# A hybrid short-convolution and S5 block on eight cores: nine u units, some glu units and the small products at other places in the stream

## The chip, the cores and the metric

One Trainium2 chip, all 8 of its cores. Each core computes 64 of the 512 tokens and reads all the weights itself. The metric is the device time of the slowest core, in microseconds (us).

## The reference, cut to what matters

```python
h = rms_norm(x, norm_pre_g)                                  # x (1, 512, 2048)
proj = h @ w_in                                              # w_in (2048, 6144)
b_gate, c_gate, v, z_conv = split(proj[..., :4096], 4)       # 1024 columns each
u, z_ssm = split(proj[..., 4096:], 2)
y_conv = b_gate * causal_dwconv(c_gate * v, conv_w, conv_b) * silu(z_conv)
y_ssm = s5_branch(u, ...)                                    # scan in time, gelu, halfGLU with w_glu (1024, 1024)
y_ssm = y_ssm * silu(z_ssm)
y = x + rms_norm(concat(y_conv, y_ssm) @ w_out, norm_post_g) # w_out (2048, 2048)
```

The S5 branch has 64 groups of 64 complex states. Its state at a token depends on u of all tokens before it, so u is needed for all 512 tokens of the window, everything else only for a core's own 64.

## The kernel before, in words

**The stream of units.** All weights come as 136 units of 128 x 1024 float32 (512 KB), in one order that both SyncE, which issues the loads, and TensorE follow: `unit_of` (line 66) gives the name of each. Units c, v, b, zc and zs are 16 each (one k tile of 128 rows of w_in for the core's own 64 tokens; c and v carry the halo tokens as well, L1082 and L1086, the others are L1035). Sixteen u units hold the columns of u, for the whole window: u0.0 to u0.3 are the first quarter of u's columns, and so on to u3.3. They are done in 48 products (32 with w_hi, 16 with w_lo, L1050) in four steps. The last are 8 glu units (g) and 32 units of w_out (out), the first 16 of these with mix_top (the convolution's half), the last 16 with mix_low. `U_AT` and `G_AT` (lines 54 and 55) say at which places u and g units stand; the others fill the rest in their order. A tick is a step of a u unit or another unit whole.

**Buffers.** Nine ring buffers w_raw hold arriving units; unit i waits in SyncE's queue until the unit nine places back is through TensorE (`FREE_AT`, line 85). Eleven further buffers lie over hx, the window's activations, and open four at a time behind u3.0, u3.1 and so on. All loads are in one queue, in order.

**The u units' two parts.** ScalarE rounds a unit's weights to w_hi (L563, `rounded`, called "hi" in its list; three buffers), VectorE makes the remainder w_lo (L812, `remainder`, "lo"). A u unit begins when its w_hi is there.

**The small products.** `_JOBS` (line 115) lists the jobs that TensorE does between units: (tick after which it runs, what, which, slot). Four slots are four PSUM banks; a job waits until the bank's last content has been read. They are bT (the input matrix b turned), sums and rows (the norms), uT (the core's own u turned), lam (four a quarter: GpSimd's table of powers turned, L1170), v (the earlier tokens' part, L1182), bu (L1108; it takes all the slots' banks, and these come free when VectorE has read them, `bu_taken`), y (L1191), turn (a chunk of own tokens turned, L1153) and halo (L1158).

**The lists of the other engines.** `DVE_ORDER` (line 138) and `ACT_ORDER` (line 153) are the lists of VectorE and ScalarE: each does its steps strictly in that order and waits at each for what it needs. VectorE's `quarter` (L843) cuts a quarter of the S5 branch into pieces 0 to 7: 0 and 1 need v_sb, 3 needs bu, 5 is the scan (L890), 6 has L894 and L896, 7 ends the state, which y needs. "q" 0 to 3 (`input_matrix`) ends in c_nat, which ScalarE's c_pad (L666, "cpad") needs. ScalarE's "gelu" 0 covers the first three quarters of y, "gelu" 1 the last; glu unit g0 waits for the first, g6 for the second. GpSimd makes the tables of the four quarters in turn; for quarter r + 1 it waits at L504 until the last lam transposes of quarter r are made.

**The end.** y of quarter 3, gelu, g6 and g7, chunk g turned, sigmoid, mix_low, then sixteen out units, then the post norm and the stores.

Of the kernel before, what the change touches and what calls it, by code (L numbers as in the profile page):

```python
# [98 lines left out]
def done(i):  # L99
# [16 lines left out]
    (19, "bT", 0, 0), (19, "bT", 1, 1), (21, "sums", 0, 0), (22, "bT", 2, 1), (22, "bT", 3, 0), (25, "rows", 0, 1),  # L116
    (29, "uT", 0, 0), (38, "halo", 0, 1), (38, "turn", "c", 0), (45, "lam", (0, 0), 2), (45, "lam", (0, 1), 1),
    (45, "lam", (0, 2), 0), (46, "lam", (0, 3), 2), (49, "v", (0, 0), 1), (49, "v", (0, 1), 0), (53, "bu", 0, -1),
    (61, "lam", (1, 0), 0), (61, "lam", (1, 1), 1), (61, "lam", (1, 2), 2), (62, "lam", (1, 3), 0),
    (67, "v", (1, 0), 1), (67, "v", (1, 1), 2), (67, "y", 0, 0), (67, "uT", 1, 3), (67, "halo", 1, 1),  # L120
# [9 lines left out]
for _after, _what, _which, _slot in _JOBS:  # L130
# [8 lines left out]
    ("own", 0), ("rest", 0), ("sum", 0), ("lo", 0), ("own", 1), ("rest", 1), ("sum", 1), ("rest", 2), ("own", 2),  # L139
    ("sum", 2), ("lo", 1), ("own", 3), ("rest", 3), ("sum", 3), ("rest", 4), ("own", 4), ("rest", 5), ("sum", 4),  # L140
    ("lo", 2), ("own", 5), ("sum", 5), ("rest", 6), ("own", 6), ("rest", 7), ("sum", 6), ("own", 7), ("sum", 7),
    ("lo", 3), ("norms", 0), ("zero", 0), ("q", 0), ("lo", 4), ("rows", 0), ("q", 1), ("q", 2), ("q", 3), ("lo", 5),
    ("lo", 6), ("lo", 7), ("piece", (0, 0)), ("piece", (0, 1)), ("piece", (0, 2)), ("piece", (0, 3)),
# [1 line left out]
    ("halo", 1), ("piece", (1, 1)), ("piece", (1, 2)), ("lo", 9), ("turn", "v"), ("y", 0), ("lo", 10),
    ("piece", (1, 3)), ("piece", (1, 4)), ("piece", (1, 5)), ("turn", "b"), ("piece", (1, 6)), ("piece", (1, 7)),
    ("y", 1), ("lo", 11), ("turn", "zc"), ("piece", (2, 0)), ("lo", 12), ("piece", (2, 1)), ("piece", (2, 2)),
    ("piece", (2, 3)), ("lo", 13), ("piece", (2, 4)), ("piece", (2, 5)), ("piece", (2, 6)), ("piece", (2, 7)),
# [1141 lines left out]
```

## Time and profile before

| | |
|---|---|
| time, median of 3 runs | 292.83 us (292.55 to 295.05) |
| profiled execution, span of its slowest core (core 2) | 286.8 us |
| that execution's spans, all cores | 280.6 to 286.8 us |
| TensorE busy | 256.2 us (89%) |
| VectorE, ScalarE, GpSimd busy | 159.2, 85.6, 153.9 us |
| read from HBM | 77.78 MB, 85.4% of 16 DMA engines' time |
| mean granted TensorE clock, core 2 | 0.990 |

The profiled execution's own time outside the span is not recorded; the span is 6.0 us below the median of the runs.

How to read it: PE is TensorE, DVE VectorE, ACT ScalarE, POOL GpSimd, SP SyncE. In a timeline a row is start us, length us, engine, line and operation, the program's names (out<-in), the number of instructions merged and, in brackets, how long the engine had been idle and what released it. In the view by stretches a row is the stretch and its length, then the busy time of PE, PEld (weight loads), DVE, ACT and POOL, each with its instructions, the granted clock, the share of the DMA engines and GB/s. In a list of waits the columns are the us in total, how often, and the longest. Numbers behind a name in the order of a program (w_raw_53) are buffers.

### The profile page before, as it was taken

Reading aid. Unit: us, or ns where it says so; the run is one execution under the profiler, and the core shown is the slowest. Engines: PE = TensorE matmul, PEld = TensorE weight load, DVE = VectorE, ACT = ScalarE, POOL = GpSimd, SP = SyncE. Lnnn points to the kernel's source line nnn. Section 1 sums busy time; section 2 is a strip of 40 time slices with the busy share of each in tenths; the row PEclk is TensorE's granted clock in tenths of the full one; section 3 lists DMA queues with packets and bytes.
Section 4 is the critical chain, followed back from the end, with each engine's and each line's share of the span. In section 5 each row is a group of like instructions: output and inputs, shape, how many; then the busy total and the mean of one; then the engine's idle time right before and its main releaser. Section 6 shows DMA issues by size and latency. Waiting matters only on the chain.

```text
span 286.8 us, 5492 instructions; the slowest of 8 cores (280.6 to 286.8 us)
## 1 busy us (share of the span) xinstructions
PE 256.2 (89%) x2168; PEld 158.6 (55%) x2168; DVE 159.2 (56%) x262; ACT 85.6 (30%) x140; POOL 153.9 (54%) x325
## 2 busy tenths in 40 slices
PE   0799799999999999999998898999999999898670
PEld 0377475865944947568644832855989844232110
DVE  0677686793010399669952995306994149920004
...
GB/s 157 297 330 330 317 344 346 274 259 170 286 136 313 142 189 297 132 301 258 246 267 306 321 188 317 332 329 329 351 246 298 327 349 286 368 331 326 322 182 73
DMA packets 21962, 78.66 MB, mean 274 GB/s; under 512 B 2608, under 2 KB 2736, under 8 KB 21936
## 3 DMA queue, kind: packets, MB, share of 16 engines
q1 hardware_dynamic: 21488, 77.87, 85.4%
...
HBM read 77.78 MB, written 0.52 MB: 273 GB/s over the span
## 4 chain that ended last, share of the span: by engine, by line
PE 62%; DMA 25%; DVE 7%; ACT 2%; issue 2%; DVEq 0%; SPq 0%; ACTq 0%
PE psum L1050 29%; DMA w_raw<-weights 18%; PE psum L1035 10%; PE psum L1082 9%; DMA b_nat<-b_in 7%; PE psum L1086 5%; PE psum L1182 2%; PE psum L1170 2%; DVE prod L856 1%; DVE halves L858 1%; DVE state L890 1%; PE psum L1108 1%; ACT w_hi L563 1%; PE psum L1153 1%; PE psum L1147 1%
## 5 line engine op out<-in xcount | busy, mean ns | idle before, releaser
L1050 PEld LDWEIGHTS psum<-w_hi,hx 128*128 128x128 f32 x512 | 63.3, 193 | 13.1 <-issue 7.5
L1050 PE MATMUL psum<-w_hi,hx 128*128 128x256 f32 x512 | 67.1, 288 | 3.4 <-ACT w_hi L563 3.4
L1082 PE MATMUL psum<-w_raw,h_own 128*32 128x512 f32 x256 | 42.1, 612 | 9.1 <-DMA w_raw<-weights 9.1
L812 DVE TENSOR_TENSOR w_lo<-w_raw,w_hi 128x1024 fp32r<-128x1024 f32 x16 | 20.8, 1306 | 48.4 <-ACT w_hi L563 48.3
L1035 PE MATMUL psum<-w_raw,h_own 128*64 128x512 f32 x192 | 44.3, 600 | 1.4 <-DMA w_raw<-weights 1.4
L1050 PE MATMUL psum<-w_lo,hx 128*128 128x256 f32 x256 | 33.8, 284 | 0.0
L1050 PEld LDWEIGHTS psum<-w_lo,hx 128*128 128x128 f32 x256 | 32.0, 192 | 0.1
L1086 PE MATMUL psum<-w_raw,h_halo 128*32 128x512 f32 x128 | 32.0, 607 | 0.0
L856 DVE TENSOR_TENSOR prod<-v_sb,b_nat 128x512 f32<-128x512 f32 x16 | 18.6, 1204 | 16.8 <-ACT v_sb L636 14.5
L563 ACT ACTIVATE w_hi<-w_raw 128x1024 fp32r<-128x1024 f32 x16 | 16.9, 1056 | 36.2 <-DMA w_raw<-weights 36.2
L1035 PEld LDWEIGHTS psum<-w_raw,h_own 128*64 128x64 f32 x192 | 12.5, 136 | 25.6 <-issue 20.6
L1035 PE MATMUL psum<-w_raw,mix_low 128*64 128x512 f32 x64 | 16.2, 609 | 5.5 <-DMA w_raw<-weights 4.1
L1082 PEld LDWEIGHTS psum<-w_raw,h_own 128*32 128x32 f32 x256 | 9.0, 110 | 21.3 <-issue 11.3
L628 ACT ACTIVATE lam_t<-psum 128x512 f32<-128x512 f32 x16 | 8.6, 598 | 28.2 <-PE psum L1170 28.1
L430 POOL TENSOR_SCALAR prep<-prep 128x32 f32<-128x32 f32 x27 | 14.2, 525 | 2.3
L1035 PE MATMUL psum<-w_raw,mix_top 128*64 128x512 f32 x64 | 15.4, 601 | 0.0
L1086 PEld LDWEIGHTS psum<-w_raw,h_halo 128*32 128x32 f32 x128 | 7.6, 112 | 12.2 <-issue 12.2
L742 DVE SCALAR_TENSOR_TENSOR hx<-xs,par,hx 128x512 fp32r<-128x512 f32 x16 | 11.5, 757 | 5.1 <-ACT hx L547 5.1
L424 POOL TENSOR_TENSOR cross<-turn 128x16 f32<-128x16 f32 (+5 forms) x24 | 14.1, 587 | 0.0
L423 POOL TENSOR_TENSOR turn<-turn 128x16 f32<-128x16 f32 (+5 forms) x24 | 14.0, 584 | 0.0
L1035 PEld LDWEIGHTS psum<-w_raw,mix_low 128*64 128x64 f32 x64 | 3.8, 135 | 17.8 <-DMA w_raw<-weights 13.9
L547 ACT ACTIVATE hx<-xs,par 128x512 fp32r<-128x512 f32 x16 | 10.7, 713 | 6.6 <-DMA xs<-window 6.6
...
## 6 DMA issues: line engine op xcount, KB each, us to landing
w_raw<-weights SPq DMA_DIRECT2D x136, 512.0 KB, 10.2
...
```

The costliest lines, as they stand in the source:

```text
L423: tt(dst, src, on_both(by[:, 0, :], m), mult)
L424: link(tt(cross[:, :, :, 0:m], src, on_both(by[:, 1, :], m), mult))
L430: return pool.tensor_scalar(out_, in_, s1, None, op0)
L547: act.activation(hx[:, k, 0, :], xs[:, k, :], ACT.Copy, scale=col("g_pre", k)).then_inc(h_hi_ready, 1)
L563: act.activation(w_hi[n % HI][:, :], w_raw[BUFFER[i]][:, :], ACT.Copy).then_inc(w_hi_ready, 1)
L742: return dve.scalar_tensor_tensor(out=out_, in0=in0, scalar=scalar, in1=in1, op0=op0, op1=op1)
L812: tt(w_lo[BUFFER[i]][:, :], w_raw[BUFFER[i]][:, :], w_hi[n % HI][:, :].bitcast(F32), sub).then_inc(w_lo_ready, 1)
L856: ins = tt(prod[:, :, :, half, :], v_sb[:, half, :, :, :], by, mult)
L1035: ins = pe.matmul(psum[h * OWN:(h + 1) * OWN, bank, :], left, raw[:, h * N:(h + 1) * N], start=first, stop=last)
L1050: ins = pe.matmul(psum[:, U_BANK + t // 2, t % 2 * UN:(t % 2 + 1) * UN], hx[:, k, h_part, t * P:(t + 1) * P], (lo if w_part else hi)[:, c ...
L1082: pe.matmul(psum[at:at + QTOK, bank, :], h_own[:, k, q * QTOK:(q + 1) * QTOK], raw[:, h * N:(h + 1) * N], start=k == 0, stop=k == KT - 1)
L1086: ins = pe.matmul(psum[at:at + QTOK, HALO_BANK[n], :], h_halo[:, k, :], raw[:, h * N:(h + 1) * N], start=k < 2, stop=k >= KT - 2)
```

## The change

Nothing is computed otherwise. Nine of the sixteen u units move: 8 to 7, 18 to 20, 23 to 21, 38 to 39, 52 to 55, 63 to 66, 88 to 86, 91 to 90 (and with them the units between), and six glu units go one or two places forward. Since the host lays the weights in the order of `unit_of`, the loads move with the units. The jobs get other ticks and in some cases other slots, and the two lists follow.

```diff
-U_AT = (1, 5, 8, 13, 18, 23, 31, 38, 47, 52, 63, 77, 88, 91, 92, 93)
-G_AT = (103, 104, 105, 106, 107, 108, 116, 117)
+U_AT = (1, 5, 7, 13, 20, 21, 31, 39, 47, 55, 66, 77, 86, 90, 92, 93)
+G_AT = (101, 102, 103, 105, 106, 108, 115, 116)
...
 _JOBS = [
...
-    (67, "turn", "v", 2), (91, "bu", 1, -1), (94, "lam", (2, 0), 0), (94, "lam", (2, 1), 1), (94, "lam", (2, 2), 2),
-    (94, "lam", (2, 3), 3), (94, "turn", "b", 0), (107, "y", 1, 1), (109, "turn", "zc", 2), (119, "v", (2, 0), 3),
+    (76, "uT", 1, 3), (91, "bu", 1, -1), (94, "lam", (2, 0), 0), (95, "turn", "b", 3), (96, "lam", (2, 1), 1),
+    (97, "lam", (2, 2), 2), (101, "lam", (2, 3), 3), (104, "y", 1, 1), (109, "turn", "zc", 2), (117, "v", (2, 0), 3),
...
```

Of the other jobs, bT (2 and 3) go from tick 22 to 24, bu of quarter 0 from 53 to 59, of quarter 2 from 123 to 127, of quarter 3 from 147 to 152, turn zs from 145 to 147, y of quarter 3 from 161 to 160.

TensorE at u1.0 and u1.1 (w_hi_68 with the first w_lo, and w_hi_69), before:

```order
L1163 MATMUL psum<-par,u_own 128x64 x2
L1050 MATMUL psum<-w_hi_68,hx 128x256 x32
L1050 MATMUL psum<-w_lo_58,hx 128x256 x16
L1082 MATMUL psum<-w_raw_50,h_own 32x512 x4
L1086 MATMUL psum<-w_raw_50,h_halo 32x512 x2
L1082 MATMUL psum<-w_raw_51,h_own 32x512 x4
L1086 MATMUL psum<-w_raw_51,h_halo 32x512 x2
L1082 MATMUL psum<-w_raw_52,h_own 32x512 x4
L1086 MATMUL psum<-w_raw_52,h_halo 32x512 x2
L1082 MATMUL psum<-w_raw_53,h_own 32x512 x4
L1086 MATMUL psum<-w_raw_53,h_halo 32x512 x2
L1050 MATMUL psum<-w_hi_69,hx 128x256 x12
```

The same place of TensorE's stream, now:

```order
L1163 MATMUL psum<-par,u_own 128x64 x2
L1082 MATMUL psum<-w_raw_49,h_own 32x512 x4
L1086 MATMUL psum<-w_raw_49,h_halo 32x512 x2
L1082 MATMUL psum<-w_raw_50,h_own 32x512 x4
L1086 MATMUL psum<-w_raw_50,h_halo 32x512 x2
L1050 MATMUL psum<-w_hi_68,hx 128x256 x32
L1050 MATMUL psum<-w_lo_60,hx 128x256 x16
L1050 MATMUL psum<-w_hi_69,hx 128x256 x24
L1158 MATMUL psum<-par,halo_c 128x4 x4
```

Four c and v units stood between the two u units; now two stand ahead of the first and the second follows at once.

TensorE from the end of unit 61 to u2.2 (w_hi_68), with bu of quarter 1 (L1108), the lam transposes of quarter 2 (L1170) and chunk b turned (L1153), before:

```order
L1108 MATMUL psum<-u_turned,b_all 128x64 x16
L1035 MATMUL psum<-w_raw_57,h_own 64x512 x2
L1050 MATMUL psum<-w_hi_68,hx 128x256 x24
L1170 MATMUL psum<-par,lam 128x128 x16
L1153 MATMUL psum<-par,tokens_146 128x128 x4
L1050 MATMUL psum<-w_hi_68,hx 128x256 x8
L1050 MATMUL psum<-w_lo_58,hx 128x256 x16
```

The same place, now:

```order
L1108 MATMUL psum<-u_turned,b_all 128x64 x16
L1035 MATMUL psum<-w_raw_57,h_own 64x512 x2
L1035 MATMUL psum<-w_raw_49,h_own 64x512 x2
L1035 MATMUL psum<-w_raw_50,h_own 64x512 x2
L1170 MATMUL psum<-par,lam 128x128 x4
L1035 MATMUL psum<-w_raw_51,h_own 64x512 x2
L1153 MATMUL psum<-par,tokens_146 128x128 x4
L1050 MATMUL psum<-w_hi_68,hx 128x256 x12
L1170 MATMUL psum<-par,lam 128x128 x4
L1050 MATMUL psum<-w_hi_68,hx 128x256 x12
L1170 MATMUL psum<-par,lam 128x128 x4
```

Three plain units moved ahead of u2.2, and the four groups of lam transposes, which stood in a row in its middle, are spread from two units ahead of it to two units behind it.

VectorE at pieces 3 to 5 of quarter 1 (L878 is the first to read bu, L890 the scan, L812 with w_hi_68 is w_lo of u2.2), before:

```order
L742 SCALAR_TENSOR_TENSOR mix_top<-cv,par,mix_top 128x64 x16
L742 SCALAR_TENSOR_TENSOR y<-u_turned,par,psum 128x64 x2
L812 TENSOR_TENSOR w_lo_58<-w_raw_49,w_hi_68 128x1024
L878 TENSOR_TENSOR state<-psum,turn_107 128x4x2x64
L879 TENSOR_TENSOR by_sin<-psum,turn_107 128x4x2x64
```

The same place of its list, now:

```order
L742 SCALAR_TENSOR_TENSOR mix_top<-cv,par,mix_top 128x64 x16
L878 TENSOR_TENSOR state<-psum,turn_107 128x4x2x64
L879 TENSOR_TENSOR by_sin<-psum,turn_107 128x4x2x64
L878 TENSOR_TENSOR state<-psum,turn_107 128x4x2x64
L879 TENSOR_TENSOR by_sin<-psum,turn_107 128x4x2x64
L883 TENSOR_TENSOR state<-state,by_sin 128x512
L884 TENSOR_TENSOR state<-state,by_sin 128x512
L885 TENSOR_TENSOR state<-state,prev 128x16
L812 TENSOR_TENSOR w_lo_61<-w_raw_52,w_hi_68 128x1024
L890 SCALAR_TENSOR_TENSOR state<-decay,state 128x512 x2
```

The w_lo of u2.2 went from ahead of the reading of bu to behind pieces 3 and 4; y of quarter 0 went further forward.

## Rows read from the trace of the kernel before

**Rows 1.** Busy time by stretches, core 2.

```profile
core 2 of [0, 1, 2, 3, 4, 5, 6, 7], span 286.8 us
...
60.00:140.00 80.00, 80.00 (x771) 52.01 (x762) 44.98 (x51) 19.46 (x33) 76.10 (x138) 1.00 0.74 227
140.00:165.00 25.00, 22.88 (x181) 16.24 (x180) 16.40 (x41) 3.81 (x6) 20.06 (x56) 1.00 0.96 289
165.00:181.00 16.00, 13.99 (x95) 4.65 (x93) 11.14 (x9) 3.63 (x6) 13.79 (x24) 1.00 0.87 263
...
205.00:215.00 10.00, 10.00 (x77) 8.48 (x76) 9.83 (x15) 2.10 (x2) 0.00 (x0) 1.00 0.86 281
215.00:260.00 45.00, 42.27 (x379) 24.28 (x379) 23.91 (x42) 8.73 (x14) 0.00 (x0) 1.00 1.00 326
```

**Rows 2.** Timeline of TensorE: bT behind b_pad, u1.0, four units, u1.1.

```profile
43.82 1.07 PE L1147 MATMUL psum<-par,b_pad 128*128 128x128 f32 x8 [0.69 <-ACT b_pad L656]
...
61.12 4.10 PE L1050 MATMUL psum<-w_hi,hx 128*128 128x256 f32 x32
...
67.07 1.06 PE L1082 MATMUL psum<-w_raw,h_own 128*32 128x512 f32 x8
...
72.38 1.70 PE L1050 MATMUL psum<-w_hi,hx 128*128 128x256 f32 x12
```

**Rows 3.** Timeline of TensorE: bu of quarter 3, six mix_low units, the last unit.

```profile
236.54 1.12 PE L1108 MATMUL psum<-u_turned,b_all 32*128 32x64 f32 x32 [0.59 <-DVE z_gate L953]
...
258.69 5.37 PE L1035 MATMUL psum<-w_raw,mix_low 128*64 128x512 f32 x24 [1.25 <-DVE mix_low L959]
...
278.00 1.08 PE L1035 MATMUL psum<-w_raw,mix_low 128*64 128x512 f32 x4 [0.18 <-DMA w_raw<-weights]
```

**Rows 4.** The load's line, the one issue at 170.1: unit 77.

```profile
L380 SPq DMA_DIRECT2D w_raw<-weights x1: 680/680/680, 170.1 to 170.1; - x1
...
DMA to landing us min/median/max: 9.8/9.8/9.8
```

**Rows 5.** Waits of TensorE, 140 to 205.

```profile
PE psum L1050 <- ACT w_hi L563: 1.6, 2, 1.0
PE psum L1035 <- DMA w_raw<-weights: 1.4, 3, 0.7
PE psum L1170 <- issue: 1.2, 1, 1.2
PE psum L1108 <- ACT lam_t L628: 0.5, 1, 0.5
```

**Rows 6.** Timeline of ScalarE at w_hi of u2.2, and of VectorE, quarters 1 and 3.

```profile
154.97 1.06 ACT L563 ACTIVATE w_hi<-w_raw 128x1024 fp32r<-128x1024 f32 x1 [4.62 <-DMA w_raw<-weights]
...
157.79 0.68 DVE L878 TENSOR_TENSOR state<-psum,turn 128x512 f32<-128x512 f32 x1
...
159.58 0.68 DVE L879 TENSOR_TENSOR by_sin<-psum,turn 128x512 f32<-128x512 f32 x1
...
164.82 4.58 DVE L894 TENSOR_TENSOR by_sin<-state,turn 128x512 f32<-128x512 f32 x2
...
240.18 0.69 DVE L878 TENSOR_TENSOR state<-psum,turn 128x512 f32<-128x512 f32 x1
...
246.62 1.29 DVE L894 TENSOR_TENSOR by_sin<-state,turn 128x512 f32<-128x512 f32 x2
```

**Rows 7.** The issue of the 21st load; timeline of VectorE and ScalarE at the input matrix.

```profile
L380 SPq DMA_DIRECT2D w_raw<-weights x1: 327/327/327, 46.8 to 46.8; - x1
...
DMA to landing us min/median/max: 8.7/8.7/8.7
...
55.87 0.27 DVE L761 TENSOR_TENSOR prep<-prep,par 128x32 f32<-128x32 f32 x1
...
65.68 1.23 DVE L812 TENSOR_TENSOR w_lo<-w_raw,w_hi 128x1024 fp32r<-128x1024 f32 x1
...
65.79 1.34 ACT L666 ACTIVATE c_all<-c_nat,par 128x512 f32<-128x512 f32 x2 [1.44 <-DVE c_nat L776]
```

More of the change, by code:

```diff
@@ L115 @@
 _JOBS = [
[L116 to L120, printed above, removed]
-    (67, "turn", "v", 2), (91, "bu", 1, -1), (94, "lam", (2, 0), 0), (94, "lam", (2, 1), 1), (94, "lam", (2, 2), 2),
[4 rows of a table removed]
+    (19, "bT", 0, 0), (19, "bT", 1, 1), (21, "sums", 0, 0), (24, "bT", 2, 1), (24, "bT", 3, 0), (25, "rows", 0, 1),
+    (29, "uT", 0, 0), (37, "halo", 0, 2), (38, "turn", "c", 0), (45, "lam", (0, 0), 2), (45, "lam", (0, 1), 1),
+    (45, "lam", (0, 2), 0), (46, "lam", (0, 3), 2), (49, "v", (0, 0), 1), (49, "v", (0, 1), 0), (59, "bu", 0, -1),
+    (61, "lam", (1, 0), 0), (62, "lam", (1, 1), 1), (62, "lam", (1, 2), 2), (63, "lam", (1, 3), 2),
[6 rows of a table added]
     (166, "turn", "g", 1),
@@ L138 @@
 DVE_ORDER = (
[L139 to L143, printed above, removed]
@@ L144 @@
-    ("piece", (0, 4)), ("piece", (0, 5)), ("piece", (0, 6)), ("piece", (0, 7)), ("lo", 8), ("piece", (1, 0)),
[L145 to L148, printed above, removed]
@@ L149 @@
-    ("lo", 14), ("lo", 15), ("y", 2), ("u", 3), ("piece", (3, 0)), ("turn", "zs"), ("piece", (3, 1)),
-    ("piece", (3, 2)), ("piece", (3, 3)), ("piece", (3, 4)), ("piece", (3, 5)), ("piece", (3, 6)),
-    ("piece", (3, 7)), ("y", 3), ("gated", 0), ("turn", "g"), ("half", 0),
+    ("own", 0), ("rest", 0), ("sum", 0), ("lo", 0), ("own", 1), ("rest", 1), ("sum", 1), ("rest", 2), ("rest", 3),
+    ("lo", 1), ("own", 2), ("own", 3), ("sum", 2), ("sum", 3), ("rest", 4), ("own", 4), ("sum", 4), ("rest", 5),
@@ new lines @@
+    ("lo", 2), ("own", 5), ("own", 6), ("sum", 5), ("rest", 6), ("rest", 7), ("sum", 6), ("own", 7), ("sum", 7),
+    ("lo", 3), ("norms", 0), ("zero", 0), ("q", 0), ("lo", 4), ("q", 1), ("q", 2), ("q", 3), ("rows", 0), ("lo", 5),
+    ("lo", 6), ("piece", (0, 0)), ("piece", (0, 1)), ("piece", (0, 2)), ("lo", 7), ("piece", (0, 3)),
+    ("piece", (0, 4)), ("piece", (0, 5)), ("piece", (0, 6)), ("piece", (0, 7)), ("lo", 8), ("piece", (1, 0)),
+    ("halo", 1), ("y", 0), ("piece", (1, 1)), ("piece", (1, 2)), ("lo", 9), ("turn", "v"), ("piece", (1, 3)),
@@ L152 @@
+    ("y", 3), ("gated", 0), ("turn", "g"), ("half", 0),
 )
 ACT_ORDER = (
[L154 to L157 removed]
@@ L158 @@
[L158 to L162 removed]
+    ("round", 0), ("square", 0), ("hi", 0), ("round", 1), ("round", 2), ("square", 1), ("square", 2), ("hi", 1),
@@ new lines @@
+    ("round", 3), ("square", 3), ("round", 4), ("square", 4), ("hi", 2), ("round", 5), ("square", 5), ("round", 6),
+    ("round", 7), ("angles", 0), ("square", 6), ("pad", 0), ("square", 7), ("hi", 3), ("bT", 0), ("pad", 1),
+    ("bT", 1), ("root", 0), ("bT", 2), ("bT", 3), ("hi", 4), ("u", 0), ("cpad", 0), ("hi", 5), ("chunk", 0),
+    ("uT", 0), ("decay", 0), ("halo", 0), ("turn", "c"), ("lam", (0, 0)), ("hi", 6), ("lam", (0, 3)),
+    ("lam", (0, 1)), ("lam", (0, 2)), ("hi", 7), ("v", (0, 0)), ("v", (0, 1)), ("lam", (1, 1)), ("lam", (1, 2)),
@@ L165 @@
-    ("uT", 3), ("turn", "zs"), ("gelu", 0), ("gelu", 1), ("chunk", 5), ("turn", "g"), ("half", 0),
+    ("hi", 13), ("hi", 14), ("hi", 15), ("decay", 3), ("u", 3), ("chunk", 4), ("v", (3, 0)), ("uT", 3),
+    ("v", (3, 1)), ("turn", "zs"), ("gelu", 0), ("gelu", 1), ("chunk", 5), ("turn", "g"), ("half", 0),
 )
```

18 lines of the change are left out of this document (8 added, 10 removed), and 7 rows, old and new, of the table _JOBS.

## The prediction

> **What bounds the kernel now.** Time is read from one profiled execution, slowest core 2: span 286.8 us [rows 1]. The median of the runs shown is 292.83, so 6.0 us lie outside the span; I make the sum inside the span and add 6.0. A difference of about 1% (2.9 us) is what a measurement of this kernel can tell from none.
>
> I read the stretches first. From 60 to 140 TensorE is busy 80.00 of 80.00 us while the DMA engines are at 0.74; after 140 it turns round: DMA stands at 0.96, then 0.87, later 0.86 in 205 to 215, TensorE has gaps, and the rest is full [rows 1]. So the first part ends when TensorE is through its work, the last when the bytes are in. Two rates carry this: a u unit takes TensorE 67.07 - 61.12 = 5.95 us and the four c/v units after it (72.38 - 67.07)/4 = 1.33 each [rows 2]; a plain later unit takes 5.37/6 = 0.90 [rows 3]. The weights of unit 77 landed at 170.1 + 9.8 = 179.9 [rows 4]; the last unit's at 278.0, where TensorE begins it [rows 3]. Between them lie units 78 to 135 and 1 MB of residual and gain, 60 transfers in 98.1 us, 1.64 each. Hence a u unit gives the loads time for 3.6 transfers and a plain one for 0.55. With nine ring buffers and a load that is released nine units back, long plain stretches starve TensorE, and a late u unit drains the queue behind it.
>
> The waits of TensorE between 140 and 205 are then the second view: 1.6 for w_hi, 1.4 for weights, 1.2 without a releaser shown, 0.5 for lam_t, 4.7 us in all [rows 5]. The 1.2 is the lam transposes of quarter 2 (the profile names no releaser; this is my reading of the code): their banks come free when VectorE has read bu of quarter 1, from 157.79 to 159.58 + 0.68 = 160.26 [rows 6]. VectorE was late because its list put w_lo of u2.2 first, and that waits for w_hi, whose weights landed at 154.97 [rows 6].
>
> **The change part by part.** No work is added or removed: the same matmuls, transfers and vector operations. All is position.
>
> *Head.* u0.2 goes one place earlier (8 to 7). Whatever it gains is lost at 43.82, where TensorE waits for b_pad [rows 2]; that hangs on the b_nat transfer, which is issued at the same place in SP's queue. The sums of squares go behind w_lo in VectorE's list, which can delay ScalarE's squares by 1 to 2 us; the same wait covers it. Cost 0.
>
> *u1.0 and u1.1 go from 18 and 23 to 20 and 21.* In a stretch that TensorE fills, order alone costs nothing. But the chain beside it tightens. The weights of u1.0 are now the 21st transfer, which landed at 46.8 + 8.7 = 55.5 [rows 7]. ScalarE rounds (1.06 [rows 6]), VectorE forms w_lo (1.23): 57.8. Only then come the rest of the input-matrix steps, which before began at 55.87 and were over when the next w_lo began at 65.68, 9.8 us [rows 7]: 67.6. In ScalarE's list c_pad (1.34) now stands ahead of w_hi of u1.1 (1.06), so that is ready at 70.1 (with 0.1 for the hand-overs). TensorE wants it after two more units and u1.0: 61.12 + 2 x 1.33 + 5.95 = 69.7. New wait: 0.4, taken as 0.5, all on the path, as TensorE is full until 140. Bounds: 0 if VectorE is less disturbed. At the other end each of the chain's six wide operations takes what one of L894's pair takes beside GpSimd, 4.58/2 = 2.3 (without it 1.29/2 [rows 6]): 13.8, against 9.8 less seven small ones of 0.27 [rows 7], 7.9: 5.9 more, 6.4 in all. I take 0.5, since the very rows of this chain already contain GpSimd's work.
>
> *bu of quarter 0 six ticks later, u1.3 one later.* bu of quarter 0 is now made six units later, right ahead of u1.3, and VectorE, which reads it in 160.26 - 157.79 = 2.5 us, frees the banks half a us before TensorE, two steps of 1.5 into u1.3, wants them for lam of quarter 1. Cost 0, cover 0.5.
>
> *u2.1 to 55, u2.2 to 66, with lam of quarter 2 spread over ticks 94 to 101.* Here is the gain. u2.2 starts after three more plain units; its weights are then long in, so the 1.0 of its w_hi wait goes. bu of quarter 1 keeps its place behind unit 61: it ended about 154.0 (w_hi ready at 154.97 + 1.06 = 156.0 [rows 6], less the longest wait of 1.0 [rows 5] and unit 62, 0.9), 154.5 with the new wait. VectorE now takes it ahead of w_lo, at once, and is through at 157.0; TensorE does units 62 to 64 meanwhile, to 157.2: the 1.2 goes. Because units 63 to 65 finish before u2.2 rather than after it, three more loads are out when it starts; the queue behind it does not run dry, and the three short waits for weights (1.4), the 0.6 before u2.3 and the 0.5 for lam_t go too, as u2.3's own weights land about 4 us earlier. TensorE: 4.7 - 0.5 = 4.2 us.
>
> The DMA side must give the same, or the end does not move. Lost share: 25 x 0.04 = 1.0 from 140 to 165, 16 x 0.13 = 2.1 from 165 to 181, 10 x 0.14 = 1.4 from 205 to 215 [rows 1], 4.5 in all; the stretch from 215 on is full. The last is the drain behind u3.0; that goes because u3.0 at 86 and u3.1 at 90 open the first eight of the eleven further buffers one and two places earlier. 4.5 - 0.5 = 4.0. Bounds of this: half of the 2.1 less the new wait, 0.6, and the 4.7 of the waits.
>
> *y of quarter 1 at tick 104 for 107.* It needs VectorE's L894 and L896, 4.58 us for one pair with GpSimd running [rows 6]. GpSimd resumes when the transposes lam (2, 3) are made, which is now tick 101, near 168.5; VectorE does both pairs from about 163 to 166, in GpSimd's idle time. So no wait; if they did meet, both pairs would take some 9 instead of 2.6 us, and TensorE, there near 171, would wait about 3. Beside this row the Trainium skill (SBUF — State Buffer, Who interferes with whom) has a rule: a tensor_tensor with both inputs in SBUF and a GpSimd operation that reads SBUF shut each other out for a whole instruction. By that rule, the trace agrees (4.58 against 1.29), a quarter moved clear of GpSimd runs at its undisturbed rate, as I count it.
>
> *Tail.* bu of quarter 3 moves from tick 147 to 152, behind three glu units that wait for gelu. It was begun at 236.54 [rows 3], and VectorE read it from 240.18 on [rows 6]. Now: 236.54 - 4.1 + 5 x 0.90 + about 2 for gelu = 239, so VectorE's quarter gains only 1 us of the 4, and turn g stands six units behind y3 instead of five (0.9 back). mix_low therefore starts TensorE at 258.7 as before [rows 3]. TensorE alone would then be through 16 x 0.90 = 14.4 later, at 273.1; the weights hold it to 278.0 - 4.0 = 274.0 and one unit more, 275.1. Before, it was 278.00 + 1.08 = 279.1. Behind it lie the same 7.7 us, to 286.8. The tail is not moved by the late bu, but it caps the gain at 279.1 - 273.1 = 6.0.
>
> Sum: 286.8 - 4.0 = 282.8 in the span, 288.8 as measured.
>
> **The rivals.**
> 1. *The transfers do not repay.* Each core's queue is full, but the rate is not its own: the stretch from 140 to 165 moved 289 GB/s at share 0.96, the one from 215 to 260 326 at 1.00 [rows 1]. If gaps closed in one queue slow the others, half of the 4.5 comes back, less the 0.5: gain 1.8, 291.0. For it: those rows; against: two separate counts, waits and share, agree on 4.
> 2. *The new wait at u1.1 is the large one* (6.4). TensorE is 5.9 later than I say from there on, mix_low starts near 264.6, 14.4 more is 279.0: gain 0.1, 292.7. Against it: the chain's own rows.
> 3. *Slower: the transfers slow down as they close ranks.* From unit 77 on, all cores draw without a gap. If a transfer takes 1.75 instead of 1.64, the 60 of them take 105.0: with unit 77 landing at 175.9 the last lands at 280.9, 2.9 later than now, 295.7. It decides from 1.70 a transfer (102.1/60) on. For it: 289 GB/s is 1.81 us for 512 KB from 140 to 165. Against it: 215 to 260 has no gap at 1.61 us. The Trainium skill (HBM Reference, Specifications) says that two cores of a domain share its bandwidth, some 358 GB/s each; at that figure the 60 would take an estimated 88 us; the rows show 98.1, so the trace stays below the page's figure and decides.
> 4. *It does nothing*: the loads are released as late as before and the wait only moves to unit 75, behind u2.2: 292.8. Against it: before, u2.2 starts with 71 released, now with 74.
>
> **How the numbers follow.** Forecast 0.53; rival 1 0.18; rival 2 0.10; rival 3 0.11; rival 4 0.08. Faster by over 1%: nearly all of the first and the upper fifth of rival 1, 0.56. Slower by over 1%: half of rival 3 and a rest for an unseen wait, 0.08. Within: 0.36. Range: the cap of 6.0 gives 286.8 at the low end; above it takes in rivals 1, 2 and 4 and ends at 293.0.
>
> **What would show it.** Right: u1.1 starts with a w_hi wait of about 0.5 near 70; u2.2 and lam of quarter 2 without waits; unit 77's weights land near 175.9, u2.3 starts near 177; DMA share at 0.97 or more from 165 on; TensorE waits some 3 us for y3 and over 1 for gelu, at no cost; mix_low starts near 258.7 and its sixteen units have fewer and shorter waits for weights. Wrong: a w_hi wait of several us at u1.1; a wait at y of quarter 1; a share still near 0.87 behind u2.2; 1.7 us or more a transfer; or mix_low starting after 261 on the slowest core, which would make the vector chain of quarter 3 the end.

## The result and the profile after

The changed kernel took 303.65 us (median of 4 runs, 302.55 to 304.5), the kernel before 292.92 beside it: ratio 1.035 [1.030, 1.040]. It is 3.5% slower, where 288.8 had been forecast with a range that ended at 293.0: 14.9 us above the forecast. Its profiled execution took 303.45 us, with a span of 301.7 on core 3, so only 1.8 us lie outside the span and not the 6.0 that the prediction added. Inside the span the sum had ended at 282.8, so there 18.9 us are to be found. In some executions the cores of a die run at a lower clock and take longer; the times below leave these out, except for the kernel before in the first group of experiments, which had two to six cores at a mean clock of 0.91 to 0.92 in all its 13 executions (0.97 or more in the other two groups), so that its 295.2 us are too long and the ratios to it too low.

First four of the changed kernel's cores, with span and mean granted clock:

```profile
core 1: 287.9 us, clock 0.985
...
core 3: 301.7 us, clock 0.940
...
core 5: 290.7 us, clock 0.974
...
core 7: 301.3 us, clock 0.943
```

The cores spread over 14 us, and by and large a core that takes longer has the lower mean clock, on both dies (cores 0 to 3 and 4 to 7). So it is not a matter of a die, and each core has to be looked at. The timeline of TensorE on core 3, at the places where it idles between the head and the post norm, with what follows:

```profile
77.46 5.05 PE L1050 MATMUL psum<-w_hi,hx 128*128 128x256 f32 x24 [5.66 <-ACT w_hi L563]
...
137.57 1.10 PE L1191 MATMUL psum<-state,c_all 128*32 128x64 f32 x32 [4.47 <-DVE state L742]
139.46 1.87 PE L1158 MATMUL psum<-par,halo_v 128*128 128x4 f32 x8 [0.78 <-ACT v_sb L636]
...
251.80 2.80 PE L1035 MATMUL psum<-w_raw,y 128*64 128x512 f32 x12 [1.61 <-ACT y L710]
...
267.25 1.10 PE L1191 MATMUL psum<-state,c_all 128*32 128x64 f32 x32 [3.73 <-DVE state L742]
268.28 3.68 PE L1035 MATMUL psum<-w_raw,mix_top 128*64 128x512 f32 x8
...
278.82 15.36 PE L1035 MATMUL psum<-w_raw,mix_low 128*64 128x512 f32 x64 [1.25 <-DVE mix_low L959]
```

The row at 77.46 is u1.1 and waits 5.66 us; the one at 137.57 is y of quarter 0 and waits 4.47. Neither wait was there before: 60 to 140 had been busy for all of its 80 us [rows 1], and u1.1's products ran unbroken behind four full units [rows 2]. Between 145 and 250, where the kernel before waited 4.7 us in 140 to 205 [rows 5], nothing is left. The waits for gelu (1.61) and for y3's state (3.73) were predicted too. From bu of quarter 1 to the last u unit TensorE does the same work in both kernels; here are the two rows of the kernel before, then those of the changed one:

```profile
152.98 1.12 PE L1108 MATMUL psum<-u_turned,b_all 32*128 32x64 f32 x32
...
221.67 4.00 PE L1050 MATMUL psum<-w_hi,hx 128*128 128x256 f32 x32
```

```profile
170.82 1.12 PE L1108 MATMUL psum<-u_turned,b_all 32*128 32x64 f32 x32
...
234.96 4.10 PE L1050 MATMUL psum<-w_hi,hx 128*128 128x256 f32 x32
```

It took 68.7 us before and 64.1 now. So the predicted gain of the middle, some 4 us, is there.

The same core by stretches (length, busy time of PE, PEld, DVE, ACT and POOL, granted clock, DMA share, GB/s):

```profile
71.80:77.40 5.60, 0.00 (x1) 0.00 (x0) 3.36 (x3) 2.27 (x3) 5.38 (x10) 0.79 0.31 111
77.50:81.00 3.50, 3.50 (x16) 3.50 (x17) 1.17 (x1) 1.88 (x4) 3.03 (x12) 0.50 0.00 0
...
141.00:145.00 4.00, 4.00 (x12) 1.48 (x14) 3.93 (x4) 0.00 (x0) 3.78 (x10) 0.50 0.00 0
...
165.00:181.00 16.00, 15.92 (x121) 9.09 (x121) 9.84 (x20) 2.49 (x4) 0.00 (x0) 1.00 0.98 314
...
205.00:215.00 10.00, 10.00 (x94) 7.05 (x91) 6.55 (x9) 4.19 (x8) 0.00 (x0) 1.00 1.01 321
```

Two things to see. Behind each of the two waits the clock stands at 0.50, the 1.2 GHz level, while TensorE is busy again: a wait costs more than its length. And the DMA share is 0.98 from 165 to 181, where it was 0.87, and 1.01 from 205 to 215, where it was 0.86 [rows 1], as forecast; only, the 10.9 us of waits ahead of it (5.66, 4.47 and 0.78) and the low clock behind them cost more than it gives. At the end the transfers no longer decide at all: the sixteen mix_low units run in one piece, 15.36 us, where the last unit before waited for its weights [rows 3].

Why w_hi of u1.1 is late is in the timelines of ScalarE and VectorE:

```profile
57.75 1.06 ACT L563 ACTIVATE w_hi<-w_raw 128x1024 fp32r<-128x1024 f32 x1 [1.22 <-DMA w_raw<-weights]
...
75.12 1.34 ACT L666 ACTIVATE c_all<-c_nat,par 128x512 f32<-128x512 f32 x2 [14.38 <-DVE c_nat L776]
76.36 1.04 ACT L563 ACTIVATE w_hi<-w_raw 128x1024 fp32r<-128x1024 f32 x1
```

```profile
58.91 1.52 DVE L812 TENSOR_TENSOR w_lo<-w_raw,w_hi 128x1024 fp32r<-128x1024 f32 x1 [4.15 <-ACT w_hi L563]
60.35 0.61 DVE L761 TENSOR_TENSOR prep<-prep,par 128x32 f32<-128x32 f32 x1
...
66.03 2.78 DVE L772 TENSOR_TENSOR c_nat<-c_nat,per_state 128x512 f32<-128x512 f32 x1
...
73.35 1.74 DVE L776 TENSOR_TENSOR c_nat<-c_nat,c_tmp 128x512 f32<-128x512 f32 x1
```

The chain is the one that the prediction followed, link by link. The second w_hi needs nothing from VectorE; it stands behind c_pad (L666) in ScalarE's list, and c_pad had to wait 14.38 us. The input-matrix steps took 60.35 to 75.02, 14.7 us, against 9.8 before [rows 7]; their last four wide steps took 2.78, 2.28, 2.27 and 1.74 us.

Why y of quarter 0 waits is in VectorE's chain from bu to state, and in what GpSimd does beside it:

```profile
120.12 0.69 DVE L878 TENSOR_TENSOR state<-psum,turn 128x512 f32<-128x512 f32 x1 [1.90 <-PE psum L1108]
...
124.90 3.97 DVE L890 TENSOR_TENSOR_SCAN state<-decay,state 128x512 f32<-128x512 f32 x2
...
132.27 2.73 DVE L899 TENSOR_TENSOR state<-state,by_sin 128x512 f32<-128x512 f32 x1
134.93 2.38 DVE L742 SCALAR_TENSOR_TENSOR state<-state,by_sin 128x512 f32<-128x512 f32 x1
```

```profile
65.41 2.85 POOL L505 TENSOR_TENSOR lam<-turn,size_n 128x1024 f32<-128x1024 f32 x1
...
131.66 2.80 POOL L505 TENSOR_TENSOR lam<-turn,size_n 128x1024 f32<-128x1024 f32 x1
134.54 2.23 POOL L423 TENSOR_TENSOR lam<-lam,jump 128x1024 f32<-128x1024 f32 x1
```

The chain takes 137.31 - 120.12 = 17.2 us, beside the wide steps of GpSimd's tables for quarter 2. The row at 65.41 begins the same steps for quarter 0, and the four slow c_nat steps above, from 66.03 on, lie beside them. In the kernel before it began at 65.80, when c_nat was through: c_pad started at 65.79 [rows 7]. There the chain of quarter 0 was shorter and y had time to spare, as the end of the chain and y show (before, core 2):

```profile
118.64 0.74 DVE L742 SCALAR_TENSOR_TENSOR state<-state,by_sin 128x512 f32<-128x512 f32 x1
...
124.54 0.69 PE L1191 MATMUL psum<-state,c_all 128*32 128x64 f32 x32
```

The state was ready at 119.38 and y wanted it at 124.54, 5.2 us later; the chain had begun at 108.74 and taken 10.6 us.

### The profile page after: what moved, and what is told of

Same layout as the page of the kernel before. It is cut to its first block, busy times and chain, and to the rows that moved or that the text cites. A ratio compares the mean times of both kernels' runs of the same rounds, so it can differ in the third digit from the quotient of the medians.

```text
span 301.7 us, 5493 instructions; the slowest of 8 cores (287.9 to 301.7 us)
## 1 busy us (share of the span) xinstructions
PE 264.8 (88%) x2168; PEld 165.3 (55%) x2168; DVE 156.5 (52%) x262; ACT 85.1 (28%) x140; POOL 149.4 (50%) x325
## 4 chain that ended last, share of the span: by engine, by line
PE 65%; DVE 17%; DMA 8%; ACT 4%; SPq 2%; issue 2%; DVEq 0%; ACTq 0%
PE psum L1035 24%; PE psum L1050 23%; PE psum L1082 6%; DMA xs<-window 5%; PE psum L1086 3%; DMA w_raw<-weights 3%; DVE state L890 2%; PE psum L1170 2%; PE psum L1182 2%; PE psum L1108 1%; SPq L380 1%; ACT w_hi L563 1%; DVE by_sin L894 1%; PE psum L1153 1%; DVE state L742 1%
## 5 line engine op out<-in xcount | busy, mean ns | idle before, releaser
L1050 PE MATMUL psum<-w_hi,hx 128*128 128x256 f32 x512 | 70.1, 296 | 7.7 <-ACT w_hi L563 7.7
L1050 PEld LDWEIGHTS psum<-w_hi,hx 128*128 128x128 f32 x512 | 66.0, 201 | 18.0 <-ACT w_hi L563 11.3
L1035 PE MATMUL psum<-w_raw,h_own 128*64 128x512 f32 x192 | 47.7, 630 | 0.0
L812 DVE TENSOR_TENSOR w_lo<-w_raw,w_hi 128x1024 fp32r<-128x1024 f32 x16 | 20.2, 1264 | 47.1 <-ACT w_hi L563 46.9
L856 DVE TENSOR_TENSOR prod<-v_sb,b_nat 128x512 f32<-128x512 f32 x16 | 12.6, 825 | 27.2 <-ACT v_sb L636 27.2
L1035 PE MATMUL psum<-w_raw,mix_top 128*64 128x512 f32 x64 | 17.5, 658 | 0.0
L504 POOL TENSOR_TENSOR jump<-turn,size_n 128x8 f32<-128x8 f32 x8 | 2.9, 385 | 28.6 <-PE psum L1170 28.4
L1035 PE MATMUL psum<-w_raw,mix_low 128*64 128x512 f32 x64 | 15.4, 642 | 1.3 <-DVE mix_low L959 1.3
L1086 PEld LDWEIGHTS psum<-w_raw,h_halo 128*32 128x32 f32 x128 | 7.6, 112 | 12.2 <-issue 12.2
L423 POOL TENSOR_TENSOR turn<-turn 128x16 f32<-128x16 f32 (+5 forms) x24 | 11.7, 487 | 0.0
L878 DVE TENSOR_TENSOR state<-psum,turn 128x512 f32<-128x512 f32 x8 | 5.5, 686 | 11.9 <-PE psum L1108 11.9
```

The source lines that it names most:

```text
L423: tt(dst, src, on_both(by[:, 0, :], m), mult)
L812: tt(w_lo[BUFFER[i]][:, :], w_raw[BUFFER[i]][:, :], w_hi[n % HI][:, :].bitcast(F32), sub).then_inc(w_lo_ready, 1)
L856: ins = tt(prod[:, :, :, half, :], v_sb[:, half, :, :, :], by, mult)
L1035: ins = pe.matmul(psum[h * OWN:(h + 1) * OWN, bank, :], left, raw[:, h * N:(h + 1) * N], start=first, stop=last)
L1050: ins = pe.matmul(psum[:, U_BANK + t // 2, t % 2 * UN:(t % 2 + 1) * UN], hx[:, k, h_part, t * P:(t + 1) * P], (lo if w_part else hi)[:, c ...
L1086: ins = pe.matmul(psum[at:at + QTOK, HALO_BANK[n], :], h_halo[:, k, :], raw[:, h * N:(h + 1) * N], start=k < 2, stop=k >= KT - 2)
```

## The experiments

The kernels ran in three groups (the expectations say calls), each on one chip with the kernel before beside them; the changed kernel itself was in none. A ratio is the time over that of the kernel before in the same group, with its 95% interval. The kernel before came out at 295.2, 293.3 and 290.6 us, the first of these with the low clock described above. The cleared kernel below came out at 286.4 us in the first group and in the third, at ratios of 0.970 and 0.986; the second of these is the one to go by. The cleared kernel with the old tail took 289.3 us in the second group and 287.2 in the third, so times of different groups are comparable to about 2 us only. Anything finer is read inside one group.

The theory drawn from this profile, called A: the loss is the two new waits, each with a stretch of low clock behind it, and the late part gains as forecast. Against it stood: a wait costs only its length; the transfers set the end; the late part loses too.

**First group: take the wait at u1.1 away.** This is called the cleared kernel from here on.

```
 DVE_ORDER:
-... ("lo", 4), ("q", 1), ("q", 2), ("q", 3), ("rows", 0), ("lo", 5),
+... ("lo", 4), ("rows", 0), ("q", 1), ("lo", 5), ("q", 2), ("q", 3),
 ACT_ORDER:
-... ("hi", 4), ("u", 0), ("cpad", 0), ("hi", 5), ("chunk", 0), ("uT", 0), ("decay", 0),
+... ("hi", 4), ("u", 0), ("hi", 5), ("chunk", 0), ("uT", 0), ("cpad", 0), ("decay", 0),
```

> The changed kernel, with the weights of u1.1 rounded on ScalarE ahead of c_pad (chunk 0 and uT 0 ahead of it too), and VectorE's rows and w_lo of u1.1 ahead of its wide c_nat steps. Theory A (the loss is two new waits of TensorE, at u1.1 and at y of quarter 0, and each is followed by a stretch at a granted clock near 0.5 to 0.6 that costs about 2 us more): the w_hi wait at u1.1 (5.66 us) goes, the matmuls behind it take 3.1 instead of 5.05 us, and nothing behind gives it back: 303.6 - 7.6 = 296.0. Theory B (the wait costs its own length only): 298.0. Theory C (the transfers, not the waits, set the end in the changed kernel): within 2 us of 303.6. The wait at y of quarter 0 stays at 4 to 5 us by all three.

Measured: 286.4 us, ratio 0.970 [0.967, 0.974] in this group, 0.986 in the third. Far more than any theory gave: 17 us below the changed kernel's 303.65. The 0.986 is also what the forecast had promised for the whole change (288.8 for 292.83). The wait at y of quarter 0 had gone as well, which no theory had. The timelines of TensorE and VectorE in this kernel, core 6, answer to those of the changed kernel:

```profile
70.15 3.04 PE L1050 MATMUL psum<-w_hi,hx 128*128 128x256 f32 x24
...
123.71 0.69 PE L1191 MATMUL psum<-state,c_all 128*32 128x64 f32 x32
...
125.32 2.80 PE L1035 MATMUL psum<-w_raw,h_own 128*64 128x512 f32 x12
```

```profile
110.80 0.69 DVE L878 TENSOR_TENSOR state<-psum,turn 128x512 f32<-128x512 f32 x1 [0.28 <-PE psum L1108]
...
114.93 2.34 DVE L890 TENSOR_TENSOR_SCAN state<-decay,state 128x512 f32<-128x512 f32 x2
...
120.69 0.91 DVE L742 SCALAR_TENSOR_TENSOR state<-state,by_sin 128x512 f32<-128x512 f32 x1
```

and GpSimd's first wide step of quarter 2:

```profile
132.28 2.39 POOL L505 TENSOR_TENSOR lam<-turn,size_n 128x1024 f32<-128x1024 f32 x1
```

TensorE and VectorE come 9.3 us earlier to the chain (110.80 for 120.12), and it takes 10.8 us for 17.2. GpSimd's step comes at 132.28 for 131.66: it did not move. As it looks here, the first wait bred the second: it pushed VectorE's chain to where GpSimd works in wide steps. That is called theory A', and it is tried directly by the last run.

**First group: bu of quarter 0 back behind tick 53.**

```
-(59, "bu", 0, -1)
+(53, "bu", 0, -1)
```

> The changed kernel with bu of quarter 0 back behind tick 53 (six units earlier), all else as changed. Theory A: VectorE has the state of quarter 0 some 5 to 8 us earlier, the wait of 4.5 us at y of quarter 0 and the 0.8 behind it go, and so does the low clock behind them (2.6): 303.6 - 7.9 = 295.7, with the w_hi wait at u1.1 still there. Theory B (waits at their own length): 298.3. Rival D (VectorE and ScalarE are late for another reason, their lists or GpSimd beside them, and not since bu is late): the wait at y of quarter 0 stays above 3 us and the time within 2 us of 303.6.

Measured: 292.9 us, ratio 0.992 [0.989, 0.995], 10.7 us below the changed kernel, where 7.9 were expected. On its slowest core the wait at u1.1 is as before the edit (5.56 us) and the chain still falls beside GpSimd: it starts at 116.67, only 3.5 us earlier, since VectorE's pieces and w_lo now stand in its way, and takes 16.3 us. y waits 2.20 instead of 4.47, and the clock still falls a little later. Cores 1, 3, 4, 5 and 6 waited 3.8 to 5.4 us at u1.1 but not at y, and took 286.0 to 289.9. On core 7 the chain started at 109.06, took 11.0 us, there was no wait, and the span was 281.0 against 292.7. Theory A had the place right and the form wrong: the loss there is no fixed price, it is had or not had by core.

**First group: the old head, and the filler.** The third kernel has U_AT's first eight places, the small products up to tick 63 and both lists up to quarter 0 as before, and the rest as changed:

```
-U_AT = (1, 5, 7, 13, 20, 21, 31, 39, 47, 55, 66, 77, 86, 90, 92, 93)
+U_AT = (1, 5, 8, 13, 18, 23, 31, 38, 47, 55, 66, 77, 86, 90, 92, 93)
```

> The kernel before up to tick 63 (its first eight u places, small products and both lists up to quarter 0), and the changed kernel from there on. Theory A (both new waits come from the early part, and the late part alone gains about 4 us but for some 2 to 3 us in its tail): 292.9 - 4 + 2 = 291, between 289 and 292; no w_hi wait at u1.1, no wait of several us at y of quarter 0. Rival E (the late part itself loses by 3 us or more, by transfers or by the y3 and gelu waits of the tail): 296 or more. Rival F (the late part is worth nothing either way): 293.

Measured: 287.6 us, ratio 0.974 [0.969, 0.979]: neither wait is there. Rivals E (296 or more) and F (293) fall. How much the late part is worth can't be read from this ratio, as the kernel before ran at a low clock beside it; the middle alone, below, answers that.

The fourth gives TensorE something to do while it waits:

```
+if i == U_AT[5] and step == 0:
+    for _ in range(42):
+        pe.matmul(psum[:, CHUNK_BANK[1], 0:UN], hx[:, 0, 0, 0:P], hx[:, 1, 0, 0:UN], start=True, stop=True)
...
-for q in range(QT):
+for q in range(QT * (5 if which == (1, 1) else 1)):
+    q = q % QT
```

> The changed kernel with work for TensorE put into its two waits: 42 matmuls of 128x256 into an unused bank ahead of u1.1 (about 5.4 us), and the 32 small matmuls of v (1, 1) done five times over (4 us more) ahead of y of quarter 0. Nothing that is waited for comes earlier. Theory A (the fall of the granted clock behind a wait is a cost of its own, 1.9 us at u1.1 and some 2.6 us at y of quarter 0): the products behind take 3.1 and 2.8 us as in the kernel before, 303.6 - 4.5 = 299.1. Theory B (the slow products behind the waits have another cause, such as reading beside VectorE or late w_lo): 303.6 or a little more.

Measured: 299.6 us, ratio 1.015 [1.012, 1.018], some 4 us below the changed kernel, where 4.5 were expected. The timeline of TensorE, core 6, the filler and u1.1, then the twelve products behind y of quarter 0:

```profile
69.93 5.20 PE L1029 MATMUL psum<-hx 128*128 128x256 f32 x42
75.53 3.14 PE L1054 MATMUL psum<-w_hi,hx 128*128 128x256 f32 x24 [0.40 <-ACT w_hi L563]
...
137.28 4.49 PE L1039 MATMUL psum<-w_raw,h_own 128*64 128x512 f32 x12
```

On this core w_hi of u1.1 was ready only at 75.48, so without the filler TensorE would have idled for over 5 us; its 24 products take 3.14 instead of 5.05 us, and the granted clock in 75.70 to 79.00 is 1.00 where it was 0.50. So the low clock is a cost of its own, 1.9 us here. Cores 0, 2 and 7 show the same. On cores 1, 3 and 5 w_hi was ready within half a us of the filler's start (on core 1 at 70.14, for 70.61), so there was no wait to fill; core 4 lies between. At y of quarter 0 the filler did not cover the wait: 0.9 to 2.8 us of idle time stayed, and the twelve products took 2.79 us on three cores but 4.3 to 5.1 on the other five. So the number came out near the 299.1 that was expected, but not for the whole reason: only the 1.9 us at u1.1 are shown to come from the clock.

**Second group: the mirror, the middle alone, and two variants of the cleared kernel.** The first has the changed kernel up to tick 63 and the kernel before from there on.

> The changed kernel up to tick 63 (its first eight u places, small products and both lists up to quarter 0) and the kernel before from there on: the mirror of the run with the old head, which came out at 0.974 of the time before. Theory A' (the head makes the whole loss: the wait at u1.1, and by it the late bu of quarter 0 whose vector chain then lies beside GpSimd's wide steps): slower than the kernel before by at least what the changed kernel is (1.035), as the late part's gain is missing too: 1.035 to 1.06, w_hi wait at u1.1 of 4 to 6 us and a state wait of 3 us or more at y of quarter 0. Rival G (the loss needs both parts together): 1.00 to 1.02.

Measured: 305.8 us, ratio 1.042 [1.033, 1.051]. There were waits of 4.1 to 5.1 us at u1.1 and 3.1 to 4.3 at y of quarter 0 on cores 0, 2 and 3; core 1 had neither and took 283.7 us, against 295.4 to 303.5. The head makes the loss, with or without the late part.

The second is the kernel before with only u2.1, u2.2, u3.0 and u3.1 at 55, 66, 86 and 90 and what stands in ticks 64 to 142:

```
-U_AT = (1, 5, 8, 13, 18, 23, 31, 38, 47, 52, 63, 77, 88, 91, 92, 93)
+U_AT = (1, 5, 8, 13, 18, 23, 31, 38, 47, 55, 66, 77, 86, 90, 92, 93)
```

> The kernel before, with only the middle of the change: u2.1, u2.2, u3.0 and u3.1 at 55, 66, 86 and 90, with the small products and lists of ticks 64 to 142 as changed; head, glu places, bu of quarter 3, zs and y3 as before. My forecast's gain of 4 us is that of this part: 0.986 of the time before. If the tail as changed costs something (3.7 us of wait for y3's state with low clock behind it, in the run with the old head), this is faster than that run's 0.974; if the tail as changed gains, slower than it. Theory A': 0.970 to 0.986. A rival (u2.x is worth nothing by itself): 0.995 to 1.005.

Measured: 289.3 us, ratio 0.986 [0.978, 0.995]. The middle alone gives what the forecast had for the whole change: 4.0 us, within 1.6 to 6.6 by the interval.

The third is the cleared kernel with bu of quarter 0 back at 53, the fourth the cleared kernel with the old tail (G_AT, and from tick 143 on the small products and lists of the kernel before).

> The changed kernel with the way to u1.1 cleared (0.970 of the time before by itself) and bu of quarter 0 back behind tick 53. With u1.1 cleared the wait at y of quarter 0 had gone already, with bu at 59. Theory A' (late bu costs only when the wait at u1.1 pushes it into GpSimd's wide steps): the same as without the move, 0.968 to 0.972. Rival (late bu costs something by itself): below 0.965.

> The changed kernel with the way to u1.1 cleared, and from tick 143 on the small products, the glu places and the lists of the kernel before (turn zs at 145, bu of quarter 3 at 147, y3 at 161). If the wait for y3's state (3.7 us) and the low clock behind it are on the path, this is up to 3 us faster than 0.970: 0.960 to 0.966. If the weights hold the end anyway (waits of 0.17 us at each of the last four units), no difference: 0.968 to 0.972. If the changed tail is the better one: 0.974 or more.

Measured: 289.3 us, 0.984 [0.975, 0.992], and 289.3 us, 0.984 [0.975, 0.993]. Both missed the expected numbers, which had been taken from the first group with its low ratios; they are no different from the middle alone in the same group. Whether late bu costs anything by itself can't be read from this, as the cleared kernel was not in the group.

**Third group: the cleared kernel again, and with the old tail.** The edits are those of the first and the fourth kernel above.

> The changed kernel with the way to u1.1 cleared, as in the first call, beside the three others of this call. There it came out at 0.970 of the time before; the runs of the second call lay at 0.984 to 0.986 on another chip. Theory A' and a small error of measurement: 0.970 to 0.985.

> The same with the tail of the kernel before, now in one call with the changed tail. Its last units wait for weights at 1.25 us a unit with either tail. If the transfers hold the end: within 0.5% of the cleared kernel with the changed tail. If the 3.7 us wait for y3's state counts: this one is 1% faster. If the changed tail is the better one: 1% slower.

Measured: 286.4 us, 0.986 [0.983, 0.990], just above the 0.970 to 0.985 expected, and 287.2 us, 0.987 [0.984, 0.990]. The changed tail, with its 3.73 us of wait for y3's state, neither gains nor loses. The equal times that were expected if the transfers hold the end came out, but the transfers hold it with the old tail only. TensorE on the slowest core of each, core 6 in both, first with the changed tail, then with the old one:

```profile
252.30 0.69 PE L1191 MATMUL psum<-state,c_all 128*32 128x64 f32 x32 [3.73 <-DVE state L742]
252.92 3.52 PE L1035 MATMUL psum<-w_raw,mix_top 128*64 128x512 f32 x8
...
262.83 13.95 PE L1035 MATMUL psum<-w_raw,mix_low 128*64 128x512 f32 x64 [1.25 <-DVE mix_low L959]
```

```profile
260.95 7.09 PE L1035 MATMUL psum<-w_raw,mix_low 128*64 128x512 f32 x32 [1.25 <-DVE mix_low L959]
...
277.87 1.08 PE L1035 MATMUL psum<-w_raw,mix_low 128*64 128x512 f32 x4 [0.16 <-DMA w_raw<-weights]
```

With the changed tail the sixteen mix_low units start late and run unbroken, without a wait for weights on this and five other cores; the vector chain of quarter 3, with the low clock behind its wait (eight products in 3.52 us), sets the end. With the old tail they start earlier and wait 2.3 to 4.4 us for weights on every core. The two ends happen to lie within 1 us of each other.

**Third group: ScalarE's entry alone.**

```
-("hi", 4), ("u", 0), ("cpad", 0), ("hi", 5), ("chunk", 0),
+("hi", 4), ("u", 0), ("hi", 5), ("cpad", 0), ("chunk", 0),
```

> The changed kernel with one entry of ScalarE's list moved (w_hi of u1.1 ahead of c_pad of quarters 0 and 1), VectorE's list and the rest as changed. The long wait for w_hi goes, but w_lo of u1.1 still stands behind c_nat on VectorE (ready near 77, wanted near 76) and halo_c and tokens behind c_pad on ScalarE: waits of 1 to 3 us inside u1.1 and perhaps one clock fall stay. Theory A': between the changed kernel (1.035) and the cleared one, nearer to the cleared: 0.985 to 1.005. If ScalarE's order alone is the cause: the same as the cleared kernel. If VectorE's is: no better than 1.025.

Measured: 297.1 us, ratio 1.022 [1.017, 1.026], outside the 0.985 to 1.005 expected. The timeline of its slowest core, 5:

```profile
76.47 1.03 PE L1158 MATMUL psum<-par,halo_c 128*128 128x4 f32 x8 [2.15 <-ACT halo_c L593]
...
133.37 1.10 PE L1191 MATMUL psum<-state,c_all 128*32 128x64 f32 x32 [4.52 <-DVE state L742]
```

The 5.66 us are gone, but halo_c, the next in ScalarE's list behind c_pad, takes the wait over with 2.15. That little is enough on this core for the second wait to come in full, 4.52. Cores 2, 3 and 7, which waited at neither place, took 280.3 to 284.0 us; cores 0, 1, 4 and 5, with waits of 1.4 us or more at both, 288.9 to 296.2.

**Third group: delay without a wait.** To the cleared kernel come 60 matmuls ahead of u1.1:

```
+if i == U_AT[5] and step == 0:
+    for _ in range(60):
+        pe.matmul(psum[:, CHUNK_BANK[1], 0:UN], hx[:, 0, 0, 0:P], hx[:, 1, 0, 0:UN], start=True, stop=True)
```

> The cleared kernel with 60 more matmuls of 128x256 ahead of u1.1 (about 7.6 us of full work on TensorE, into an unused bank): TensorE comes as late to bu of quarter 0 as in the changed kernel, but has neither waited nor slowed. Theory A' (a late TensorE by itself pushes VectorE's chain of quarter 0 into GpSimd's wide steps, whose time does not move with TensorE): the chain takes some 16 to 17 us instead of 10.8, the wait of 3 to 5 us at y of quarter 0 and the low clock behind it come back, and the time is the cleared one's plus 7.6 plus 5 to 8: 13 to 16 us or 4.5 to 5.5% above the cleared kernel. Rival (all engines move with TensorE, delay is only delay, or less, where the transfers had held the end): at most 7.6 us or 2.6% above it, no wait at y of quarter 0.

Measured: 302.1 us, ratio 1.041 [1.038, 1.044], against 286.4 for the cleared kernel in the same group: 15.7 us for 7.4 us of work. VectorE, GpSimd and TensorE on its slowest core, 4:

```profile
118.78 0.69 DVE L878 TENSOR_TENSOR state<-psum,turn 128x512 f32<-128x512 f32 x1 [2.82 <-PE psum L1112]
...
123.61 3.97 DVE L890 TENSOR_TENSOR_SCAN state<-decay,state 128x512 f32<-128x512 f32 x2
...
133.65 2.38 DVE L742 SCALAR_TENSOR_TENSOR state<-state,by_sin 128x512 f32<-128x512 f32 x1
```

```profile
130.37 2.80 POOL L505 TENSOR_TENSOR lam<-turn,size_n 128x1024 f32<-128x1024 f32 x1
```

```profile
136.29 0.69 PE L1195 MATMUL psum<-state,c_all 128*32 128x64 f32 x32 [4.52 <-DVE state L742]
...
139.97 4.65 PE L1039 MATMUL psum<-w_raw,h_own 128*64 128x512 f32 x12
```

VectorE's list is the cleared one, u1.1 neither waited nor slowed (its 24 products took 3.04 us), and yet the chain takes 17.3 us, y waits 4.52 and the clock falls, as in the changed kernel. Lateness alone does it. Beside the rows the Trainium skill (SBUF — State Buffer, Who interferes with whom) has the rule that VectorE with two inputs in SBUF and a GpSimd operation that reads SBUF take the shared ports in turn, a whole instruction at a time. By that rule the price grows with the width of what GpSimd is doing. The trace agrees: in the changed kernel L899 took 2.73 us beside the 2.80 of L505, while ahead of GpSimd's wide steps in the cleared kernel it took 0.69.

The cores of five kernels (the changed, the cleared, bu at 53, ScalarE's entry alone, delay without a wait; 40 cores) say how close the two must come. They are ordered by how long before GpSimd's first wide step of quarter 2 (L505) the chain starts:

| start ahead of L505, us | cores | the chain takes, us | wait at y of quarter 0, us |
|---|---|---|---|
| 11.4 to 11.7 | 12 | 17.1 to 17.3 | 4.5 to 4.6 |
| 12.4 to 12.9 | 4 | 15.8 to 16.3 | 2.2 to 3.1 |
| 13.0 to 14.8 | 5 | 13.6 to 14.6 | 0.8 to 1.9 |
| 16.5 to 17.7 | 6 | 12.2 to 13.3 | 0 to 0.4 |
| 18.3 to 21.6 | 13 | 10.8 to 12.3 | 0 |

No run moved or took away GpSimd's own work, so that it is GpSimd that slows the chain rests on this order in time and on the rule.

## Why the prediction was wrong

*Head, "cost 0".* u1.0 began at 65.79, where 63.78 was forecast; 0.93 of that is a later first transfer (it landed 10.07 us into the span), some 1.1 the head's. In the first group the kernel with the old head was not faster than the cleared one (287.6 for 286.4), so the 1.1 shows nowhere in the time.

*u1.1, "new wait 0.5".* The step that failed first. Every link was named, and the wait came where it was looked for, but it measured 5.66. The first w_hi was ready at 58.81 instead of 56.6 (2.2 us later, 0.93 of them the first transfer's), the chain took 14.7 for the assumed 9.8 (4.9), and TensorE came at 71.80 instead of 69.7 (2.1 less): 0.4 + 2.2 + 4.9 + 0.3 of longer w_lo - 2.1 = 5.7. The large term is the 9.8. It was taken over from [rows 7] with the argument that these rows already contain GpSimd's work. They contained its steps of 128x512 and less; begun 4.5 us later than in the kernel before (60.35 for 55.87 [rows 7]), the c_nat steps lay beside the 128x1024 ones and took 1.7 to 2.8 us each. The upper bound of 6.4 was sized from exactly that, and was given 0.10.

*bu of quarter 0, "cost 0, cover 0.5".* The step that failed second and cost most. It looked at the banks that lam needs and not at the state that y needs. In the kernel before, y of quarter 0 stood 5.2 us behind the state. On core 3 of the changed kernel the chain started 11.4 us later than that (120.12 for 108.74) while TensorE was ready for y only 8.6 later; that used up 2.8 of the 5.2, and the chain grew by 6.6 us (17.2 for 10.6), which took the rest and more. Measured: 4.47 + 0.78 of waits.

*The clock, not in the sum.* Behind the two waits TensorE worked at 0.50: u1.1 took 9.2 us to the next unit, where it takes 7.2 in the cleared kernel, and the rows from 137.57 on took 1.10, 1.87 and 5.39 for 0.69, 1.06 and 2.79, 3.8 us. Nowhere did the prediction ask what TensorE does after it has waited. Rival 2, the 6.4 at u1.1, was priced at 292.7 for the lack of this and of the second wait.

These make up most of the difference on TensorE: 2.0 late at u1.0, 5.7 + 2.0 at u1.1, 5.2 + 3.8 at y, 18.7 us, less the 0.5 that the sum had for u1.1; mix_low began at 278.82 for the forecast 258.7, 20.1 later. Much of the remainder lies behind the y3 wait, where eight mix_top products took 3.68 us for 1.94; it was not taken apart further.

*u2.1, u2.2 and lam spread, gain 4.2 and 4.0.* Right in mechanism, and in size where it stands alone (4.0 us, the middle alone) and in the changed kernel (64.1 us for 68.7). The waits of [rows 5] are gone and the DMA share is at 0.98 to 1.01 from 165 to 215 on core 3. *y of quarter 1 at 104:* no wait, right.

*Tail, "at no cost", mix_low at 258.7.* Both waits came as forecast, and the two tails in one group take the same time. But the step has the end wrong: in the cleared kernel mix_low started at 262.83 on the slowest core, past the 261 that the prediction had named as a sign of being wrong, and ran without a wait for weights. The vector chain of quarter 3 sets the end there, and the low clock behind the y3 wait (3.52 us for 1.94) is part of it.

*The 6.0 us outside the span.* The executions whose time and span are both known have 1.8 between the two, so the profiled execution of the kernel before, with its span of 286.8, was probably a short one, some 4 us below the runs of the median. With 1.8 the same sum would have said 284.6 and missed by more.

*Rivals.* 1, 3 and 4 did not come: no slower transfers (the share is full from 165 on), and the gain of the middle arrives. What came was rival 2's mechanism, 14.9 us above the forecast where it had been priced at 3.9, as it left out the second wait and the clock.
